# Two tile products in one 512-column matmul: high weights against high and low tokens, in the feed-forwards of 256 tokens

## Chip, cores and metric

The kernel runs on one core of a Trainium2 chip. The metric is the device time of one execution in microseconds (us), taken as the median of the runs. The profile is one profiled execution, and its span goes from the first to the last instruction.

## What is computed

Two transformer blocks run one after the other on 256 tokens of width 1024 (the first block has 256 context tokens beside them). Six feed-forwards (swiglu) lie among attention, pooling and recurrent mixers. Their core is

```
def swiglu(h, w_gate_up, w_down):
    gate, up = jnp.split(h @ w_gate_up, 2, axis=-1)
    return (jax.nn.silu(gate) * up) @ w_down
```

with `w_gate_up` of 1024 x 5632 and `w_down` of 2816 x 1024, all float32. The last feed-forward of the first block and both of the second block work on 256 tokens, the other three on 512.

## The kernel before

**Split products.** The matmuls run on operands of type float32r, which hold fewer bits than float32. Every weight and every activation is therefore cut in two: a high part (the value rounded to float32r) and a low part (what remains). A product is the sum of three matmuls that accumulate in the same PSUM columns: high weights by low tokens, low weights by high tokens, high by high. This is `mm3` (L526 to L529); the first of its two tuples `L`, `R` is the stationary operand (loaded by a LDWEIGHTS, PEld in the profile), the second is streamed. The trace names a matmul as out<-streamed,stationary.

**Weights.** All weights come as one stream of units of 128 x 2048 elements (1 MB). SP fetches a unit into one of two buffers `raw` (L2723), ScalarE writes the high part `whi` (L1221), VectorE the low part `wlo` (L1837). There are three pairs `whi`/`wlo`, so unit n+3 is cut when TensorE has finished unit n. Each engine's program calls `through()` where TensorE has finished a unit, and there the next unit is cut. The buffer `raw` is free again when its low part is written.

**Tokens.** `Hhi` and `Hlo` hold the cut activations, transposed: 8 slices k of 128 rows, up to 512 tokens wide.

**Gate and up.** `gate_up(P, N)` has 11 blocks j of 256 columns of gate and 256 of up. Stages with N = 256 are F11, G0 and G1. Their blocks 0 and 1 go another way (`part`: tokens stationary, weights streamed, then a transpose, `back`). Blocks 2 to 10 use the weights as stationary operand: a unit for gate (fills g, s = 0 and 1), then one for up (fills u), each fill 8 slices k of one `mm3` with N columns. So each stage has 9 blocks x 4 fills x 8 slices = 288 `mm3` of 256 columns, the three stages 864.

**What follows a block.** ScalarE takes the silu of each gate fill from PSUM into `XN[s]` (L1384) and frees its bank; VectorE multiplies that by the up fill from PSUM into the arena (L2091) and frees that bank. PSUM has 8 banks, given out in turn; a block takes four, each only after its former user has freed it. In the last block, ScalarE and VectorE also begin to cut the results for the down product (`part`, L1348 and L2041), which uses `Hhi[:, k, 256:512]`, so the two uses of `H` don't touch. All four engines work their instructions off in the order in which they are written out.

Of the kernel before, what the change touches and what calls it, by code (L numbers as in the profile page):

```python
# [7 lines left out]
F32R = mybir.dt.float32r  # L8
# [288 lines left out]
def build(nc, a, out):  # L297
    with ExitStack() as ctx:
        def sb(name, shape, dt=F32):
            return ctx.enter_context(nc.sbuf_tensor(name, shape, dt))  # L300
# [6 lines left out]
        raw = [sb(f"raw{i}", [128, UN]) for i in range(RAW)]  # L307
        whi = [sb(f"whi{i}", [128, UN], F32R) for i in range(CUT)]
        wlo = [sb(f"wlo{i}", [128, UN], F32R) for i in range(CUT)]
        Hhi = sb("Hhi", [128, 8, 512], F32R)  # L310
        Hlo = sb("Hlo", [128, 8, 512], F32R)
        X = sb("X", [128, 2, D])
        vec = sb("vec", [128, NVEC])
        cst = sb("cst", [128, CST["pool_c"][0]])
# [202 lines left out]
        def tensor_program(e):  # L517
# [8 lines left out]
            def mm3(o, L, R, start, stop):  # L526
                e.matmul(o, L[0], R[1], start=start, stop=False)  # L527
                e.matmul(o, L[1], R[0], start=False, stop=False)  # L528
                return e.matmul(o, L[0], R[0], start=False, stop=stop)  # L529

            def unit(k, m, ahead=0):
                n = feed.order[feed.count + ahead]
                assert units[n][1:3] == (k, m), (n, units[n][1:3], k, m)
                w.wait_ge(*V.at(("lo", n)))
                v = lambda t: t.rearrange("p (k m) -> p k m", k=k)
                return n, (v(hi_of(n)), v(lo_of(n)))
# [84 lines left out]
            def gate_up(P, N):  # L621
                nt = N // 128
                J = 1 if nt == 4 else 2
                start, got = feed.count, {}

                def part(t, u):

                    j, g = u // 2, u % 2
                    f = ("s", P, j, t)
                    if u not in got:  # L630
                        got[u] = unit(8, 256, u - (feed.count - start))
                    n, (hi, lo) = got[u]
                    if g == 0:
                        bank(f)
                    for k in range(8):
                        if u == 0:
                            ready(P, t, k, bk(f))
                        i = mm3(bk(f)[:, 256 * g:256 * g + 256],
                                (Hhi[:, k, 128 * t:128 * t + 128], Hlo[:, k, 128 * t:128 * t + 128]),
                                (hi[:, k, :], lo[:, k, :]), k == 0, k == 7)  # L640
                    names = ([f] if g else []) + ([("unit", n)] if t == nt - 1 else [])
                    if names:
                        i.then_inc(*T.up(*names))
                    if g:
                        ring.full(f)
                    if t == nt - 1:
                        through()
                        mod_steps(feed.tick())

                def back(j, p):  # L650

                    f = ("st", P, j, p)
                    b = bank(f)
                    for t in (2 * p, 2 * p + 1):
                        w.wait_ge(*V.at(("sm", P, j, t)))
                        for s in range(2):
                            o = 256 * s + 128 * (t % 2)
                            i = e.transpose(b[:, o:o + 128], SW[j, t, nt][:, 128 * s:128 * s + 128], ident())
                    i.then_inc(*T.up(f))
                    ring.full(f)  # L660

                def chunk(t):
                    part(t, 0)
                    part(t, 1)
                    if more and t == 1:
                        part(1, 2)

                more = nt == 2 and LAST[P] in GATED
                begin(P, chunk, more and (lambda: part(0, 2)))
                if nt == 2:  # L670
                    if not more:
                        part(0, 2)
                        part(1, 2)
                    back(0, 0)
                    part(0, 3)
                    part(1, 3)
                for j in range(J, NF // 2):
                    fills = [(g, P, j, s) for g in "gu" for s in range(2)]
                    bs = {f: bank(f) for f in fills}
                    for g in "gu":  # L680
                        n, (hi, lo) = unit(8, 256)
                        for s in range(2):
                            f = (g, P, j, s)
                            for k in range(8):
                                i = mm3(bs[f][:, 0:N],
                                        (hi[:, k, 128 * s:128 * s + 128], lo[:, k, 128 * s:128 * s + 128]),
                                        (Hhi[:, k, 0:N], Hlo[:, k, 0:N]), k == 0, k == 7)
                            if s == 1:
                                i.then_inc(*T.up(f, ("unit", n)))
                            else:  # L690
                                i.then_inc(*T.up(f))
                            ring.full(f)
                        through()
                        mod_steps(feed.tick())
                        if j == J and g == "g":
                            for p in range(nt // 2):
                                back(J - 1, p)
                assert len(feed.summed) < 2
# [513 lines left out]
        def scalar_program(e):  # L1212
# [137 lines left out]
            def gate_up(P, N):  # L1350
                nt = N // 128
                J = 1 if nt == 4 else 2

                def silu_tile(j, t):
                    w.wait_ge(*T.at(("s", P, j, t)))
                    e.activation(SW[j, t, nt], bk(("s", P, j, t))[:, 0:256], ACT.Silu).then_inc(*A.up(("silus", P, j, t)))

                def unit_done():
                    through()
                    mod_steps(feed.tick())  # L1360

                for t in range(nt - 1):
                    silu_tile(0, t)
                unit_done()
                silu_tile(0, nt - 1)
                unit_done()
                if nt == 2:
                    unit_done()
                    silu_tile(1, 0)
                    silu_tile(1, 1)  # L1370
                    unit_done()
                for j in range(J, NF // 2):
                    if j == NF // 2 - 1:
                        for k in range(4 if N == 256 else 1):
                            part(P, N, k)
                    if P == "F00" and j == 5:
                        for f in range(2):
                            w.wait_ge(*V.at(("rr", f)))
                            e.activation(ANGS[:, 4 + f], ANGS[:, 3], ACT.Sin).then_inc(*A.up(("sin", f)))
                    unit_done()  # L1380
                    for s in range(2):
                        w.wait_ge(*T.at(("g", P, j, s)))
                        w.wait_ge(*V.at(("mul", P, 2 * j - 2 + s)))
                        e.activation(XN[s][:, 0:N], bk(("g", P, j, s))[:, 0:N], ACT.Silu).then_inc(  # L1384
                            *A.up(("silu", P, j, s), ("free", ("g", P, j, s))))
                    if N == 512 and j == NF // 2 - 1:
                        for k in range(1, 4):
                            part(P, N, k)
                    unit_done()
# [435 lines left out]
        def vector_program(e):  # L1825
# [218 lines left out]
            def gate_up(P, N):  # L2044
# [8 lines left out]
                def back(j, p):  # L2053
# [3 lines left out]
                    if 2 * p + 2 == nt:  # L2057
                        names += [("mul", P, 2 * j), ("mul", P, 2 * j + 1)]
                    e.tensor_copy(AV[:, 2 * j:2 * j + 2, 256 * p:256 * p + 256],
                                  bk(f).rearrange("p (s t) -> p s t", s=2)).then_inc(*V.up(*names))  # L2060

                def unit_done():
                    through()
                    mod_steps(feed.tick())
# [12 lines left out]
                for j in range(J, NF // 2):  # L2077
                    if j == NF // 2 - 1:
                        for k in range(4 if N == 256 else 1):
                            part(P, N, k)  # L2080
                    if P == "F00" and j == 5:
                        rope_tables()
                    if j == J:
                        for p in range(nt // 2):
                            back(J - 1, p)
                    unit_done()
                    for s in range(2):
                        f = ("u", P, j, s)
                        w.wait_ge(*A.at(("silu", P, j, s)))
                        w.wait_ge(*T.at(f))  # L2090
                        e.tensor_tensor(AV[:, 2 * j + s, :], XN[s][:, 0:N], bk(f)[:, 0:N], ALU.mult).then_inc(  # L2091
                            *V.up(("mul", P, 2 * j + s), ("free", f)))
                    if N == 512 and j == NF // 2 - 1:
                        for k in range(1, 4):
                            part(P, N, k)
                    unit_done()
# [782 lines left out]
```

## Time and profile before

| what | value |
|---|---|
| median of 3 runs | 2510.08 us (2509.85 to 2510.18) |
| span of the profiled execution | 2507.9 us, 2.2 us under the median |
| TensorE busy (matmuls) | 2445.5 us, 98% of the span |
| VectorE busy | 1497.3 us, 60% |
| ScalarE busy | 1016.7 us, 41% |
| mean granted TensorE clock | 0.992 of full |

The page gives the span of the profiled execution and no time for it outside the span; the 2.2 us are its distance from the median. Matmuls overlap in the trace: one of 256 columns is shown with a length of about 283 ns though the next starts 120 ns later. So what one costs is read from the distance of starts, not from its length.

### The profile page before, as it was taken

The numbers are of one execution on the slowest core, as the hardware profiler recorded it, in microseconds if no ns is written. First come the engines' busy times: TensorE is split into PE (matmuls) and PEld (weight loads), VectorE is DVE, ScalarE is ACT, GpSimd is POOL, SyncE is SP. The second block draws the span as 40 slices with busy tenths as digits, with TensorE's granted clock in tenths as the row PEclk, the third lists the DMA queues.
The fourth block names the chain that finished last, engine by engine and source line by source line (L and its number), as shares of the span: only waits on it lengthen the run. The fifth ranks groups of instructions, "written<-read, shape, count | busy, mean of one in ns | idle before, by whom it ended". The sixth has DMA issues, their size and how long they took to land.

```text
span 2507.9 us, 31369 instructions
## 1 busy us (share of the span) xinstructions
PE 2445.5 (98%) x13234; PEld 2078.0 (83%) x13234; DVE 1497.3 (60%) x2150; ACT 1016.7 (41%) x1429; POOL 72.8 (3%) x82
## 2 busy tenths in 40 slices
PE   7999999999999999999999989999999999999998
PEld 4888888857888888888888859987888899887997
DVE  6778595364778496443365565456466545586544
ACT  4212225375321225322225465345555434465443
POOL 0000001200000001000000200000000000000000
PEclk9999999989999999999999999999999999999999
DMA  8556362502466363444262615554534355443553
GB/s 282 188 181 201 123 208 73 155 34 68 154 191 198 113 209 110 151 135 151 99 222 91 147 51 189 181 194 161 185 122 164 118 187 185 154 149 117 188 183 142
DMA packets 239677, 385.84 MB, mean 154 GB/s; under 512 B 8048, under 2 KB 147440, under 8 KB 239472
## 3 DMA queue, kind: packets, MB, share of 16 engines
q1 hardware_dynamic: 236176, 372.43, 45.2%
q0 software_dynamic: 3360, 11.40, 2.1%
q8 instruction: 104, 1.70, 0.3%
q14 instruction: 37, 0.30, 0.0%
HBM read 382.71 MB, written 2.99 MB: 154 GB/s over the span
## 4 chain that ended last, share of the span: by engine, by line
PE 90%; DVE 5%; ACT 3%; DMA 1%; issue 1%; SPq 0%; DVEq 0%; ACTq 0%
PE ps L527 28%; PE ps L529 28%; PE ps L528 28%; DVE wlo L1837 2%; PE ps L579 1%; PE ps L593 1%; ACT whi L1221 1%; DMA arena<-in_w_mod 1%; PE ps L843 1%; ACT arena L1457 0%; PE ps L953 0%; PE ps L938 0%; PE ps L979 0%; DVE small L2176 0%; PE ps L819 0%
## 5 line engine op out<-in xcount | busy, mean ns | idle before, releaser
L1837 DVE TENSOR_TENSOR wlo<-raw,whi 128x2048 fp32r<-128x2048 f32 x279 | 637.2, 2284 | 616.7 <-ACT whi L1221 616.5
L1221 ACT ACTIVATE whi<-raw 128x2048 fp32r<-128x2048 f32 x279 | 532.7, 1909 | 1142.9 <-PE ps L529 844.4
L527 PE MATMUL ps<-wlo,Hhi 128*128 128x512 f32 (+1 forms) x1888 | 706.4, 374 | 6.2 <-DVE Hlo L2471 3.1
L529 PE MATMUL ps<-whi,Hhi 128*128 128x512 f32 (+1 forms) x1888 | 696.4, 369 | 0.0
L528 PE MATMUL ps<-whi,Hlo 128*128 128x512 f32 (+1 forms) x1888 | 695.9, 369 | 0.0
L527 PE MATMUL ps<-Hlo,whi 128*128 128x512 f32 (+1 forms) x1896 | 642.4, 339 | 0.0
L529 PE MATMUL ps<-Hhi,whi 128*128 128x512 f32 (+1 forms) x1896 | 639.8, 337 | 0.0
L528 PE MATMUL ps<-Hhi,wlo 128*128 128x512 f32 (+1 forms) x1896 | 639.2, 337 | 0.0
L527 PEld LDWEIGHTS ps<-wlo,Hhi 128*128 128x128 f32 x1888 | 357.0, 189 | 71.5 <-issue 6.1
L529 PEld LDWEIGHTS ps<-whi,Hhi 128*128 128x128 f32 x1888 | 356.6, 189 | 59.5
L528 PEld LDWEIGHTS ps<-whi,Hlo 128*128 128x128 f32 x1888 | 357.2, 189 | 56.1
L529 PEld LDWEIGHTS ps<-Hhi,whi 128*128 128x128 f32 x1896 | 359.4, 190 | 38.1
L528 PEld LDWEIGHTS ps<-Hhi,wlo 128*128 128x128 f32 x1896 | 359.6, 190 | 36.9
L527 PEld LDWEIGHTS ps<-Hlo,whi 128*128 128x128 f32 x1896 | 359.6, 190 | 36.6
L1861 DVE SCALAR_TENSOR_TENSOR arena<-raw,sc,arena 128x512 f32<-128x512 f32 x392 | 268.8, 747 | 18.9 <-DMA raw<-in_w_mod 17.2
L2091 DVE TENSOR_TENSOR arena<-arena,ps 128x512 f32<-128x512 f32 (+1 forms) x114 | 62.3, 558 | 117.7 <-PE ps L529 117.6
L1348 ACT ACTIVATE Hhi<-arena 128x256 fp32r<-128x256 f32 (+1 forms) x129 | 58.0, 505 | 23.8 <-PE ps L529 23.8
L2041 DVE TENSOR_TENSOR Hlo<-arena,Hhi 128x256 fp32r<-128x256 f32 (+1 forms) x129 | 64.6, 550 | 0.2
L1263 ACT ACTIVATE hs<-X 128x1024 fp32r<-128x1024 f32 x22 | 23.3, 1059 | 94.1 <-DVE X L1937 42.2
L1990 DVE TENSOR_TENSOR Hlo<-arena,Hhi 128x512 fp32r<-128x512 f32 x60 | 38.8, 688 | 21.1 <-ACT Hhi L1300 20.6
L1384 ACT ACTIVATE arena<-ps 128x512 f32<-128x512 f32 (+1 forms) x114 | 49.0, 481 | 0.0
L2644 POOL TENSOR_TENSOR X<-X,arena 128x512 f32<-128x512 f32 x12 | 15.4, 1287 | 1041.9 <-DVE arena L1947 1041.9
(257 smaller groups left out, 1522.4 us busy)
## 6 DMA issues: line engine op xcount, KB each, us to landing
raw<-in_w_ffn_gate_up SPq DMA_DIRECT2D x88, 1024.0 KB, 5.1
raw<-in_w_mod SPq DMA_DIRECT2D x65, 1024.0 KB, 5.0
raw<-in_w_ffn_down SPq DMA_DIRECT2D x44, 1024.0 KB, 4.9
raw<-in_ffn_w_in SPq DMA_DIRECT2D x44, 1024.0 KB, 5.1
raw<-in_attn_w_in SPq DMA_DIRECT2D x36, 1024.0 KB, 5.1
raw<-in_ffn_w_out SPq DMA_DIRECT2D x22, 1024.0 KB, 4.9
raw<-in_w_in SPq DMA_DIRECT2D x16, 1024.0 KB, 5.0
raw<-in_mlstm_w_in SPq DMA_DIRECT2D x12, 1024.0 KB, 5.1
```

The costliest lines, as they stand in the source:

```text
L527: e.matmul(o, L[0], R[1], start=start, stop=False)
L528: e.matmul(o, L[1], R[0], start=False, stop=False)
L529: return e.matmul(o, L[0], R[0], start=False, stop=stop)
L579: i = e.matmul(b[:, 2 * k:2 * k + 2], a_[:, 128 * k:128 * k + 128], cs("pick")[:, o:o + 2], start=True, stop=True)
L1221: e.activation(hi_of(n), slot(n), ACT.Copy).then_inc(*A.up(("hi", n)))
L1348: e.activation(hi, at(ACT_AT, NF, N)[:, k, :], ACT.Copy).then_inc(*A.up(("phi", P, k)))
L1384: e.activation(XN[s][:, 0:N], bk(("g", P, j, s))[:, 0:N], ACT.Silu).then_inc(*A.up(("silu", P, j, s), ("free", ("g", P, j, s))))
L1837: e.tensor_tensor(lo_of(n), slot(n), hi_of(n).bitcast(F32), ALU.subtract).then_inc(*V.up(("lo", n)))
L1861: i = e.scalar_tensor_tensor(out=o, in0=kslot(n)[:, k, :], scalar=c, in1=o, op0=ALU.mult, op1=ALU.add)
L1990: e.tensor_tensor(Hlo[:, 4 * hb:4 * hb + 4, 128 * i:128 * i + 128], TQ[(2 * i + hb) % 4].rearrange("p (k t) -> p k t", k=4), hi.bitcast(F3 ...
L2041: e.tensor_tensor(lo, at(ACT_AT, NF, N)[:, k, :], hi.bitcast(F32), ALU.subtract).then_inc(*V.up(("plo", P, k)))
L2091: e.tensor_tensor(AV[:, 2 * j + s, :], XN[s][:, 0:N], bk(f)[:, 0:N], ALU.mult).then_inc(*V.up(("mul", P, 2 * j + s), ("free", f)))
```

## The change

`Hhi` and `Hlo` become the two halves of one tile `Hcut`. Where N is 256, `mm3_wide` takes the place of `mm3`: one matmul has the high weights stationary and streams 512 columns, 256 of the high tokens and 256 of the low, into the left and the right half of a bank; a second has the low weights stationary and streams the 256 high tokens into the right half. The block's product is then the sum of the halves. VectorE adds them with a `tensor_reduce` over pairs (`halves_sum`): for the gate into `XN[s][:, 0:256]`, from where ScalarE takes its silu in place; for the up into `XN[s][:, 256:512]`, from where the product is taken. Both fills' banks are now freed by VectorE.

```diff
-        Hhi = sb("Hhi", [128, 8, 512], F32R)
-        Hlo = sb("Hlo", [128, 8, 512], F32R)
+        Hcut = sb("Hcut", [128, 2, 8, 512], F32R)
+        Hhi, Hlo = Hcut[:, 0], Hcut[:, 1]
...
+            def mm3_wide(b, L, k, start, stop):
+
+                e.matmul(b.rearrange("p (s n) -> p s n", s=2), L[0], Hcut[:, :, k, 0:256], start=start, stop=False)
+                return e.matmul(b[:, 256:512], L[1], Hhi[:, k, 0:256], start=False, stop=stop)
...
+                                L = (hi[:, k, 128 * s:128 * s + 128], lo[:, k, 128 * s:128 * s + 128])
+                                if N == 256:
+                                    i = mm3_wide(bs[f], L, k, k == 0, k == 7)
+                                else:
+                                    i = mm3(bs[f][:, 0:N], L, (Hhi[:, k, 0:N], Hlo[:, k, 0:N]), k == 0, k == 7)
...
+                        if N == 256:
+                            w.wait_ge(*V.at(("gsum", P, j, s)))
+                            e.activation(XN[s][:, 0:N], XN[s][:, 0:N], ACT.Silu).then_inc(*A.up(("silu", P, j, s)))
+                            continue
...
+                def halves_sum(o, f):
+
+                    return e.tensor_reduce(o, bk(f).rearrange("p (s n) -> p n s", s=2), AX, ALU.add)
...
+                    if N == 256:
+                        for s in range(2):
+                            f = ("g", P, j, s)
+                            w.wait_ge(*T.at(f))
+                            w.wait_ge(*V.at(("mul", P, 2 * j - 2 + s)))
+                            halves_sum(XN[s][:, 0:256], f).then_inc(*V.up(("gsum", P, j, s), ("free", f)))
                     unit_done()
                     for s in range(2):
                         f = ("u", P, j, s)
+                        if N == 256:
+                            us = XN[s][:, 256:512]
+                            w.wait_ge(*T.at(f))
+                            halves_sum(us, f).then_inc(*V.up(("usum", P, j, s), ("free", f)))
+                            w.wait_ge(*V.at(("usum", P, j, s)))
+                            w.wait_ge(*A.at(("silu", P, j, s)))
+                            e.tensor_tensor(AV[:, 2 * j + s, :], XN[s][:, 0:N], us, ALU.mult).then_inc(
+                                *V.up(("mul", P, 2 * j + s)))
+                            continue
```

On TensorE, in the first block of this kind of stage F11, the order before is, at the seam between the gate fills s = 0 (bank ps3) and s = 1 (bank ps7):

```order
L528 MATMUL ps3<-Hhi,wlo1 128x256
L529 MATMUL ps3<-Hhi,whi1 128x256
L527 MATMUL ps7<-Hlo,whi1 128x256
L528 MATMUL ps7<-Hhi,wlo1 128x256
L529 MATMUL ps7<-Hhi,whi1 128x256
```

Each slice k has three matmuls of 256 columns. In the order after, the same stage begins so (the first row follows the last matmul of block 1):

```order
L529 MATMUL ps<-whi,Hcut 128x256
L533 MATMUL ps<-Hcut,whi 128x512 [waits vector_done,scalar_done]
L534 MATMUL ps<-Hcut,wlo 128x256
L533 MATMUL ps<-Hcut,whi 128x512
L534 MATMUL ps<-Hcut,wlo 128x256
```

There are two for each slice now, one wide and one narrow, with as many columns together as the three had.

On VectorE, at the same place, the order before has the copy of `back`, then the low parts of the units (L1837) and the products by the up fills (L2091):

```order
L2059 COPY arena<-ps 128x512 [waits matmul_done]
L1837 TENSOR_TENSOR wlo<-raw,whi 128x2048 [waits scalar_done]
L2091 TENSOR_TENSOR arena<-arena,ps 128x256 [waits matmul_done,scalar_done] x2
L1837 TENSOR_TENSOR wlo<-raw,whi 128x2048 [waits scalar_done] x2
L2091 TENSOR_TENSOR arena<-arena,ps 128x256 [waits matmul_done,scalar_done] x2
```

After the change it is (the lines of the low part and the product are now L1848 and L2116):

```order
L2070 COPY arena<-ps 128x512 [waits matmul_done]
L2075 TENSOR_REDUCE arena<-ps 128x256 [waits vector_done]
L2075 TENSOR_REDUCE arena<-ps 128x256
L1848 TENSOR_TENSOR wlo<-raw,whi 128x2048 [waits scalar_done]
L2075 TENSOR_REDUCE arena<-ps 128x256 [waits matmul_done]
L2116 TENSOR_TENSOR arena<-arena 128x256 [waits scalar_done,vector_done]
L2075 TENSOR_REDUCE arena<-ps 128x256 [waits matmul_done]
L2116 TENSOR_TENSOR arena<-arena 128x256 [waits scalar_done,vector_done]
L1848 TENSOR_TENSOR wlo<-raw,whi 128x2048 [waits scalar_done]
```

The sums of the gate fills stand ahead of the low part that follows the gate unit, and each sum of an up fill ahead of its product.

## Rows read from the trace of the kernel before

**Rows 1.** Page, busy us, share of the span, number of instructions

```profile
PE 2445.5 (98%) x13234; PEld 2078.0 (83%) x13234; DVE 1497.3 (60%) x2150; ACT 1016.7 (41%) x1429; POOL 72.8 (3%) x82
```

**Rows 2.** Page, chain that ended last, by engine and line

```profile
PE 90%; DVE 5%; ACT 3%; DMA 1%; issue 1%; SPq 0%; DVEq 0%; ACTq 0%
PE ps L527 28%; PE ps L529 28%; PE ps L528 28%; DVE wlo L1837 2%; PE ps L579 1%; PE ps L593 1%; ACT whi L1221 1%; DMA arena<-in_w_mod 1%; PE ps L843 1%; ACT arena L1457 0%; PE ps L953 0%; PE ps L938 0%; PE ps L979 0%; DVE small L2176 0%; PE ps L819 0%
```

**Rows 3.** Windows: F11 gate-up, F11 down, G0, G1; columns in the first row

```profile
core 0: us, PE busy (x) PEld busy (x) DVE busy (x) ACT busy (x) POOL busy (x), PEclk, DMA share, GB/s
1545.00:1640.00 95.00, 95.00 (x794) 95.00 (x793) 46.66 (x38) 37.13 (x39) 0.00 (x0) 1.00 0.56 183
1645.00:1695.00 50.00, 50.00 (x222) 41.42 (x222) 25.28 (x29) 23.52 (x32) 0.18 (x1) 1.00 0.56 189
2015.00:2110.00 95.00, 95.00 (x795) 95.00 (x794) 44.91 (x38) 37.16 (x37) 0.00 (x0) 1.00 0.56 181
2350.00:2440.00 90.00, 90.00 (x749) 89.87 (x749) 43.30 (x36) 34.80 (x36) 0.00 (x0) 1.00 0.55 177
```

**Rows 4.** Timeline, ScalarE, F11 gate-up: start us, length us, engine, line, [idle before <-releaser]

```profile
1565.43 1.92 ACT L1221 ACTIVATE whi<-raw 128x2048 fp32r<-128x2048 f32 x1 [3.84 <-PE ps L529]
1567.25 0.63 ACT L1384 ACTIVATE arena<-ps 128x256 f32<-128x256 f32 x2
1571.19 1.92 ACT L1221 ACTIVATE whi<-raw 128x2048 fp32r<-128x2048 f32 x1 [3.31 <-PE ps L529]
1576.95 1.92 ACT L1221 ACTIVATE whi<-raw 128x2048 fp32r<-128x2048 f32 x1 [3.84 <-PE ps L529]
```

**Rows 5.** Timeline, VectorE, F11 down: low parts of two units in turn

```profile
1647.72 2.29 DVE L1837 TENSOR_TENSOR wlo<-raw,whi 128x2048 fp32r<-128x2048 f32 x1 [2.50 <-ACT whi L1221]
1653.16 2.29 DVE L1837 TENSOR_TENSOR wlo<-raw,whi 128x2048 fp32r<-128x2048 f32 x1 [2.48 <-ACT whi L1221]
```

**Rows 6.** Timeline, TensorE, mLSTM projections: 24 matmuls with 16-column weights, then 128-column ones

```profile
2190.32 0.28 PE L527 MATMUL ps<-Hlo,whi 128*16 128x256 f32 x1
...
2193.13 0.28 PE L527 MATMUL ps<-Hlo,whi 128*128 128x256 f32 x1
...
2195.88 0.28 PE L529 MATMUL ps<-Hhi,whi 128*128 128x256 f32 x1
```

**Rows 7.** Groups by line and shape, TensorE

```profile
L527 PE MATMUL ps<-Hlo,whi 128*128 128x512 f32 x960 | 376.7, 392 | 0.0
L527 PE MATMUL ps<-Hlo,whi 128*128 128x256 f32 x928 | 263.5, 284 | 0.0
```

**Rows 8.** Groups by line and shape, VectorE and ScalarE: busy us, mean ns of one

```profile
L1837 DVE TENSOR_TENSOR wlo<-raw,whi 128x2048 fp32r<-128x2048 f32 x278 | 636.9, 2291 | 616.7 <-ACT whi L1221 616.5
L2091 DVE TENSOR_TENSOR arena<-arena,ps 128x256 f32<-128x256 f32 x54 | 22.6, 418 | 32.0 <-PE ps L529 31.8
L2176 DVE TENSOR_REDUCE small<-arena 128x1 f32<-128x512 f32 x32 | 22.0, 686 | 1.1
L2176 DVE TENSOR_REDUCE small<-ps 128x1 f32<-128x256 f32 x16 | 6.7, 418 | 0.7 <-PE ps L819 0.7
L1384 ACT ACTIVATE arena<-ps 128x256 f32<-128x256 f32 x54 | 17.1, 367 | 0.0
```

**Rows 9.** Timeline, VectorE, F11 gate-up, one block

```profile
1567.38 2.29 DVE L1837 TENSOR_TENSOR wlo<-raw,whi 128x2048 fp32r<-128x2048 f32 x1 [3.47 <-ACT whi L1221]
1569.59 0.41 DVE L2091 TENSOR_TENSOR arena<-arena,ps 128x256 f32<-128x256 f32 x1
1571.20 0.42 DVE L2091 TENSOR_TENSOR arena<-arena,ps 128x256 f32<-128x256 f32 x1 [1.20 <-PE ps L529]
1573.14 2.29 DVE L1837 TENSOR_TENSOR wlo<-raw,whi 128x2048 fp32r<-128x2048 f32 x1 [1.52 <-ACT whi L1221]
```

**Rows 10.** Page, DMA issues: KB each, us from issue to landing

```profile
raw<-in_w_ffn_gate_up SPq DMA_DIRECT2D x88, 1024.0 KB, 5.1
raw<-in_w_ffn_down SPq DMA_DIRECT2D x44, 1024.0 KB, 4.9
```

More of the change, by code:

```diff
@@ L684, in gate_up @@
                             for k in range(8):
-                                i = mm3(bs[f][:, 0:N],
-                                        (hi[:, k, 128 * s:128 * s + 128], lo[:, k, 128 * s:128 * s + 128]),
-                                        (Hhi[:, k, 0:N], Hlo[:, k, 0:N]), k == 0, k == 7)
+                                L = (hi[:, k, 128 * s:128 * s + 128], lo[:, k, 128 * s:128 * s + 128])
[3 more added lines that the diff above has]
+                                    i = mm3(bs[f][:, 0:N], L, (Hhi[:, k, 0:N], Hlo[:, k, 0:N]), k == 0, k == 7)
                             if s == 1:
```

## The prediction

> **What bounds the kernel now.** I read the page's busy shares first: TensorE has matmuls in flight for 98% of the span, VectorE works 60% of it, ScalarE 41% [rows 1]. The chain that ended last agrees: TensorE holds 90% of it, and the three lines of `mm3` hold 28% each [rows 2]. So the next look is at the stretches that the change touches, the blocks 2 to 10 of the gate-up products of F11, G0 and G1. The windows show TensorE busy in every microsecond of them, at a granted clock of 1.00, with VectorE at about half (46.66 of 95 us) and ScalarE at 39% [rows 3]. ScalarE's timeline says the same from the other side: ahead of each unit it sits idle for 3.3 to 3.8 us, and what ends that is a matmul, not a transfer [rows 4]. TensorE is the bound there, and nothing feeds it late. A change of its time per block goes straight to the end.
>
> **What a matmul costs.** Their lengths overlap, so I take distances. A unit has 48 matmuls of 256 columns; ScalarE begins the cut of a unit at 1565.43, 1571.19 and 1576.95 us, 5.76 us apart [rows 4], which is 120.0 ns each. In the down product a unit is 2 slices x 2 token tiles x 2 halves x 3 = 24 matmuls of 512 columns; the low parts stand at 1647.72 and 1653.16 us, 5.44 us apart [rows 5], which is 226.7 ns each. The count in the windows agrees to 1% (95 us for 794, 50 us for 222) [rows 3]. 256 columns more cost 106.7 ns, 0.417 ns a column. So a matmul with its own weights costs its columns plus **13.3 ns** (120.0 - 106.7, and 226.7 - 213.3 again), whether it is wide or narrow.
>
> Is that price paid for the load of weights? The projection of the gates has 24 matmuls with 16-column weights in 2193.13 - 2190.32 = 2.81 us, 117.1 ns each; the 23 distances behind them, with 128-column weights, take 2.75 us, 119.6 ns each [rows 6]. An eighth of the weights saves 2.5 ns. So the 13.3 ns are a price per matmul, of which 2.5 to 3 ns hang on the size of its weights.
>
> **TensorE after the change.** Per slice three matmuls of 256 columns become one of 512 and one of 256: 3 x 120.0 = 360.0 ns before, 226.7 + 120.0 = 346.7 ns after. The columns are the same 768; one price per matmul goes, 13.3 ns. There are 3 stages x 9 blocks x 4 fills x 8 slices = 864 of them; the trace's 928 of this form [rows 7] are these and 64 of the mLSTM projections, which stay. The sum is 864 x 13.3 ns = **11.5 us**. A block goes from 11.52 to 11.09 us.
>
> What no row shows is an operand in two pieces that lie far apart, or one matmul that writes both halves of a bank. One bound is nothing: the pieces are read like one run of 512, for 226.7 ns. The other is that each piece costs like a matmul, 2 x 120.0 ns; then all of the gain is gone. Below these, the bound is that both remaining matmuls also shed the 2.9 ns between 120.0 and 117.1, since fewer loads are in the way: 864 x 2 x 2.9 ns = 5.0 us more. I take 226.7: every 512-column matmul of the trace stands at that, with either operand streamed [rows 5, 7], and nothing there hangs on which tile is read.
>
> The Trainium skill, "TensorE: Matmul & The Clock Gate", section "Wait — 56ns, not 53.3ns?", puts the distance of warm matmuls at their columns by 2.4 GHz plus about 2.5 ns. By that the change would save 864 x 2.5 ns = 2.2 us and not 11.5 (an estimate from that page). The rows show 13.3 ns in place of the 2.5, at two widths, and they decide.
>
> **VectorE after the change.** It gets 4 `tensor_reduce` a block, 108 in all, each reading 512 elements a lane from PSUM and writing 256. The nearest rows are a reduction of 512 elements to one, 686 ns, and one of 256 from PSUM, 418 ns [rows 8]; I take 686, since it reads as much. The two products read SBUF now, at the same 418 ns. VectorE's work in a block is then 2 x 2.29 (low parts) + 2 x 0.42 + 4 x 0.69 = 8.2 us of 11.09. Before it was 5.4 of 11.52. So 74 us are added to VectorE, all beside the matmuls.
>
> Does the order hold up? Let a gate unit end at 0. The two gate sums are done by about 0.8 (the first fill's sum is early); ScalarE cuts the next unit's high part from 0 to 1.92 and then does the silus, which so find their sums ready. The low part runs from 1.95 to 4.2 us, as in the trace (1565.43 against 1567.38) [rows 4, 9]. The sum and product of up fill 0 end at 5.3, the unit's matmuls at 5.55. The sum and product of fill 1 end at 6.7, before the next low part can start (5.55 + 1.92 = 7.5). Nothing is pushed back. The low part itself is wanted two units later, at 11.09, and is ready at 4.2, so TensorE has 6.9 us of cover. Before the change VectorE stood idle in just those places, 3.47, 1.20 and 1.52 us [rows 9].
>
> **ScalarE, banks, transfers.** The silus take their input from SBUF in place of PSUM: 54 of 367 ns [rows 8], at 0.4 us or less if they grow by a tenth, and hidden. They no longer free the bank; VectorE's sum does, within 1 us of the unit's end, and that bank is next wanted a block later. SP's queue is not reordered. It must bring 1 MB per 5.55 us in place of 5.76; the down products already take one per 5.44 us with TensorE busy throughout [rows 3, 5], and a transfer lands in 5.1 us [rows 10]. At the first block of a stage the copy of `back` comes ahead of the sums and pushes the low part to about 0.7 + 0.7 + 0.7 = 2.1 us behind the unit in place of 1.95, far inside the same cover. I cost all this at nothing.
>
> **The sum.** Span 2507.9 - 11.5 = 2496.4 us; the median stands 2.2 us above the span, so 2510.1 - 11.5 = **2498.6 us**, 0.46% less.
>
> **The rivals.** *Pieces cost.* The streamed operand's two pieces, or the two targets, carry a price of their own. Nothing speaks for it but that no such matmul stands in the trace. At the full 13.3 ns the time stays at 2510.1; at half of it 2504.3.
>
> *VectorE becomes the bound.* A reduction with 256 results per lane may cost by the result, not by the element read; the reductions of the trace write one. With r for one sum, VectorE needs 5.42 + 4 r a block. It stops being hidden at r = (11.09 - 5.42) / 4 = 1.42 us, and from r = (11.52 - 5.42) / 4 = 1.53 us the kernel is slower than before. At the price of a 2048-element instruction, 2.29 us [rows 8], a block takes 14.6 us, and the 27 blocks add 27 x 3.06 = 83 us: 2593 us. Against it: 512 elements at 686 and 256 at 418 ns fit 1.05 ns for an element read plus a start. The Trainium skill, "VectorE: DVE Perf Modes", section "Rules for kernel authors", warns of `tensor_reduce` on a hot path as the slowest operation and expects one element a cycle; the 686 ns agree with that rate, and at it this rival doesn't come true.
>
> *Most of the 13.3 ns stays.* They may be paid where the streamed operand or the target changes from half to half, and only a rest of 2.5 ns (as for the small weights in [rows 6]) goes with a matmul: 864 x 2.5 ns = 2.2 us, 2507.9 us. That page of the Trainium skill would give the same time. That wide and narrow matmuls pay the same 13.3 ns speaks against it.
>
> **How the numbers follow.** The forecast has 0.80, pieces that cost 0.09 (half of it in part, half in full), VectorE as the bound 0.05, most of the price stays 0.03, and 0.03 is for a wait that I don't see, of a few us. About 0.2% (5 us) is what a measurement of this kernel can tell from no change. Faster by more than that takes the forecast and the half-priced pieces, 0.85; slower is the reduction, 0.05; within it is the rest, 0.10. The range goes from the bound below, 2510.1 - 11.5 - 5.0 = 2493.6, up to 2505, past the half-priced pieces; what lies above (the full price, the small rest, the slow reduction) has under 0.15.
>
> **What would show it.** Right: the cuts of units in these stages stand 5.55 us apart in place of 5.76, a wide and a narrow matmul together take 347 ns, and `tensor_reduce` has 108 rows near 0.69 us, with VectorE's busy time up by 74 us and idle time left ahead of every low part. Wrong, if the wide one is followed after 240 ns (pieces cost), if the sums take 1.4 us or more and matmuls wait for `wlo` (VectorE bound), or if the distances are right and the span doesn't follow, which would mean that a later stage takes the gain back.

## The result, and the profile after

| what | before | after |
|---|---|---|
| median (20 runs each, same rounds) | 2510.13 us (2508.2 to 2514.86) | 2505.57 us (2503.61 to 2508.16) |
| ratio | | 0.9981, 95% interval 0.9975 to 0.9987 |
| span of the profiled execution | 2507.9 us | 2503.7 us |
| granted clock, mean | 0.992 | 0.992 |

The kernel is faster by 4.6 us, where I had forecast 11.5. The page's first part and chain after the change, against [rows 1, 2]:

```profile
PE 2439.1 (97%) x12370; PEld 2031.6 (81%) x12370; DVE 1568.5 (63%) x2258; ACT 1019.7 (41%) x1429; POOL 72.9 (3%) x82
...
PE 88%; DVE 6%; ACT 3%; DMA 2%; issue 1%; SPq 0%; POOL 0%; DVEq 0%; ACTq 0%
```

There are 864 matmuls fewer and 108 instructions more on VectorE, whose busy time is up by 71 us. TensorE is still what the end waits for. The groups of the new or changed instructions (line, engine, out<-in, count | busy us, mean ns | idle before):

```profile
L2075 DVE TENSOR_REDUCE arena<-ps 128x256 f32<-128x512 f32 x108 | 73.7, 687 | 23.2 <-PE ps L534 23.1
L2116 DVE TENSOR_TENSOR arena<-arena 128x256 f32<-128x256 f32 x54 | 22.9, 424 | 1.9
L1391 ACT ACTIVATE arena<-arena 128x256 f32<-128x256 f32 x54 | 19.3, 402 | 0.4 <-DVE arena L2075 0.4
```

A sum costs 687 ns, against 686 in [rows 8]; the product keeps its price, the silu grew from 367 to 402 ns. VectorE's timeline over one block (against [rows 9]):

```profile
1564.53 0.69 DVE L2075 TENSOR_REDUCE arena<-ps 128x256 f32<-128x512 f32 x1 [0.76 <-PE ps L534]
1566.54 2.29 DVE L1848 TENSOR_TENSOR wlo<-raw,whi 128x2048 fp32r<-128x2048 f32 x1 [1.32 <-ACT whi L1228]
1568.74 0.68 DVE L2075 TENSOR_REDUCE arena<-ps 128x256 f32<-128x512 f32 x1
1569.46 0.42 DVE L2116 TENSOR_TENSOR arena<-arena 128x256 f32<-128x256 f32 x1
1570.18 0.69 DVE L2075 TENSOR_REDUCE arena<-ps 128x256 f32<-128x512 f32 x1 [0.29 <-PE ps L534]
1570.90 0.42 DVE L2116 TENSOR_TENSOR arena<-arena 128x256 f32<-128x256 f32 x1
1572.19 2.29 DVE L1848 TENSOR_TENSOR wlo<-raw,whi 128x2048 fp32r<-128x2048 f32 x1 [0.86 <-ACT whi L1228]
```

The low parts still wait for ScalarE (1.32 and 0.86 us) and the sums for TensorE, as worked out. So the place to look is TensorE's pace. ScalarE's timeline, units in a row (against [rows 4]):

```profile
1570.24 1.92 ACT L1228 ACTIVATE whi<-raw 128x2048 fp32r<-128x2048 f32 x1 [3.12 <-PE ps L534]
...
1598.51 1.91 ACT L1228 ACTIVATE whi<-raw 128x2048 fp32r<-128x2048 f32 x1 [3.74 <-PE ps L534]
```

Five units lie between these two, 28.27 us, so 5.654 us each where 5.76 was before and 5.55 forecast. A unit has 16 pairs of a wide and a narrow matmul: **353.3 ns a pair**, not 346.7. TensorE's own timeline has the pairs so:

```profile
1566.09 0.40 PE L533 MATMUL ps<-Hcut,whi 128*128 128x512 f32 x1
1566.33 0.28 PE L534 MATMUL ps<-Hcut,wlo 128*128 128x256 f32 x1
1566.45 0.40 PE L533 MATMUL ps<-Hcut,whi 128*128 128x512 f32 x1
1566.68 0.28 PE L534 MATMUL ps<-Hcut,wlo 128*128 128x256 f32 x1
1566.80 0.40 PE L533 MATMUL ps<-Hcut,whi 128*128 128x512 f32 x1
```

These rows are printed to 10 ns, and the pattern repeats after three pairs (1060 ns), so a mean of printed distances keeps their rounding. With the starts in whole ns, as the trace holds them, it is 236.0 ns from wide to narrow and 117.3 ns from narrow to wide (means of 240 distances each in F11), 9.3 more and 2.7 less than the forecast's 226.7 and 120.0. Half of the expected gain is missing here. The pace gives a saving of 864 x 6.7 ns = 5.8 us, ratio 0.9977, which lies in the measured interval. The spans of the two profiled executions differ by less, 4.2 us. By the starts of the same matmuls on TensorE, the changed kernel is 4.2 us ahead at one place of the mLSTM stage (2235.42 us before, 2231.22 after) and 2.7 us ahead a few matmuls on (2237.99 before, 2235.33 after). Its chain has this between them (start us, length us):

```profile
2232.98 0.43 PE ps L528
2233.41 0.43 PE ps L529
...
2235.11 0.38 PE ps L527
2235.49 0.23 PE ps L528
```

and the windows of that place, after and then before (PE busy, clock, DMA share, GB/s):

```profile
2228.00:2232.00 4.00, 2.09 (x14) 0.99 0.45 121
2232.00:2236.00 4.00, 4.00 (x11) 0.59 0.38 145
```

```profile
2232.00:2236.00 4.00, 2.19 (x17) 1.00 0.37 86
2236.00:2240.00 4.00, 4.00 (x20) 1.00 0.45 176
```

In both executions TensorE idles for half of a 4 us slice of this view. In the profiled execution of the changed kernel the granted clock is then 0.59 in the next slice: for most of it the lower level (1.2 GHz), at which matmuls of 512 columns follow each other after 430 ns in place of 230. In that of the kernel before it stays at 1.00, the upper level (2.4 GHz). That stage holds none of the changed instructions.

### The profile page after: what moved, and what is told of

Same layout as the page of the kernel before. It is cut to its first block, busy times and chain, and to the rows that moved or that the text cites. A ratio compares the mean times of both kernels' runs of the same rounds, so it can differ in the third digit from the quotient of the medians.

```text
span 2503.7 us, 29742 instructions
## 1 busy us (share of the span) xinstructions
PE 2439.1 (97%) x12370; PEld 2031.6 (81%) x12370; DVE 1568.5 (63%) x2258; ACT 1019.7 (41%) x1429; POOL 72.9 (3%) x82
## 4 chain that ended last, share of the span: by engine, by line
PE 88%; DVE 6%; ACT 3%; DMA 2%; issue 1%; SPq 0%; POOL 0%; DVEq 0%; ACTq 0%
PE ps L527 23%; PE ps L529 23%; PE ps L528 23%; PE ps L533 8%; PE ps L534 4%; DVE wlo L1848 2%; PE ps L598 1%; PE ps L584 1%; ACT whi L1228 1%; DMA arena<-rpbs 1%; DMA arena<-in_w_mod 1%; PE ps L850 1%; ACT arena L1468 0%; PE ps L960 0%; PE ps L986 0%
## 5 line engine op out<-in xcount | busy, mean ns | idle before, releaser
L1848 DVE TENSOR_TENSOR wlo<-raw,whi 128x2048 fp32r<-128x2048 f32 x279 | 637.0, 2283 | 542.5 <-ACT whi L1228 542.3
L527 PE MATMUL ps<-wlo,Hcut 128*128 128x512 f32 (+1 forms) x1888 | 706.4, 374 | 5.3 <-DVE Hcut L2501 3.1
L529 PE MATMUL ps<-whi,Hcut 128*128 128x512 f32 (+1 forms) x1888 | 696.5, 369 | 0.0
L528 PE MATMUL ps<-whi,Hcut 128*128 128x512 f32 (+1 forms) x1888 | 696.0, 369 | 0.0
L527 PEld LDWEIGHTS ps<-wlo,Hcut 128*128 128x128 f32 x1888 | 357.4, 189 | 70.6 <-issue 6.6
L529 PEld LDWEIGHTS ps<-whi,Hcut 128*128 128x128 f32 x1888 | 357.0, 189 | 59.9
L528 PEld LDWEIGHTS ps<-whi,Hcut 128*128 128x128 f32 x1888 | 357.4, 189 | 56.7
L527 PE MATMUL ps<-Hcut,whi 128*128 128x512 f32 (+1 forms) x1032 | 396.7, 384 | 0.0
L529 PE MATMUL ps<-Hcut,whi 128*128 128x512 f32 (+1 forms) x1032 | 394.4, 382 | 0.0
L528 PE MATMUL ps<-Hcut,wlo 128*128 128x512 f32 (+1 forms) x1032 | 393.8, 382 | 0.0
L533 PE MATMUL ps<-Hcut,whi 128*128 128x512 f32 x864 | 305.8, 399 | 0.0
L534 PE MATMUL ps<-Hcut,wlo 128*128 128x256 f32 x864 | 242.7, 281 | 0.0
L529 PEld LDWEIGHTS ps<-Hcut,whi 128*128 128x128 f32 x1032 | 193.2, 187 | 38.2
L528 PEld LDWEIGHTS ps<-Hcut,wlo 128*128 128x128 f32 x1032 | 193.4, 187 | 37.0
L527 PEld LDWEIGHTS ps<-Hcut,whi 128*128 128x128 f32 x1032 | 193.3, 187 | 36.6
L533 PEld LDWEIGHTS ps<-Hcut,whi 128*128 128x128 f32 x864 | 162.4, 188 | 40.3
L534 PEld LDWEIGHTS ps<-Hcut,wlo 128*128 128x128 f32 x864 | 163.2, 189 | 0.0
L2075 DVE TENSOR_REDUCE arena<-ps 128x256 f32<-128x512 f32 x108 | 73.7, 687 | 23.2 <-PE ps L534 23.1
```

The costliest lines, as they stand in the source:

```text
L533: e.matmul(b.rearrange("p (s n) -> p s n", s=2), L[0], Hcut[:, :, k, 0:256], start=start, stop=False)
L534: return e.matmul(b[:, 256:512], L[1], Hhi[:, k, 0:256], start=False, stop=stop)
L1848: e.tensor_tensor(lo_of(n), slot(n), hi_of(n).bitcast(F32), ALU.subtract).then_inc(*V.up(("lo", n)))
L2075: return e.tensor_reduce(o, bk(f).rearrange("p (s n) -> p n s", s=2), AX, ALU.add)
```

## The experiments

The forecast named pieces of the operand as the rival that costs half of the price, and its time, 2504.3, is near the measured one. So that was tested first. "Changed kernel" is the kernel after the change; all ratios are to the kernel before, on the same chip.

**Tokens laid out side by side.** The high part of a slice lies at `Hcut[:, 0, k, 0:256]`, its low part at `Hcut[:, 0, k, 256:512]`; the down product's operands use `Hcut[:, 1]` in the same way.

```diff
-                e.matmul(b.rearrange("p (s n) -> p s n", s=2), L[0], Hcut[:, :, k, 0:256], start=start, stop=False)
+                e.matmul(b, L[0], Hcut[:, 0, k, :], start=start, stop=False)
```

> The changed kernel with the tokens laid out so that the high and the low part of a slice are neighbours: the wide matmul streams one run of 512 columns. The target, the matmuls, the sums and the order are those of the changed kernel. There a wide and a narrow matmul take 353.3 ns together and a unit 5.65 us, where I had forecast 346.7 ns and 5.55. PIECES (the streamed operand in two pieces costs 6.7 ns): the pair takes 346.7 ns, a unit 5.55 us, a block 11.09 us, and the median falls by 864 x 6.7 ns = 5.8 us against the changed kernel, to about 2499.8. SEQUENCE (what costs is a wide matmul next to a narrow one, or a narrow one that adds into half of the columns just written; the operand has no part in it): the pair stays at 353.3 ns, the median at about 2505.6.

Measured: 2507.92 us against 2512.14, ratio 0.9984 (0.9975 to 0.9993). ScalarE's timeline:

```profile
1566.17 1.92 ACT L1239 ACTIVATE whi<-raw 128x2048 fp32r<-128x2048 f32 x1 [3.73 <-PE ps L546]
...
1594.44 1.92 ACT L1239 ACTIVATE whi<-raw 128x2048 fp32r<-128x2048 f32 x1 [3.13 <-PE ps L546]
```

Five units take 28.27 us, 353.3 ns a pair, with one contiguous run of 512 columns. The pieces don't cost.

**Pieces nearer to each other.**

```diff
-        Hcut = sb("Hcut", [128, 2, 8, 512], F32R)
-        Hhi, Hlo = Hcut[:, 0], Hcut[:, 1]
+        Hcut = sb("Hcut", [128, 8, 2, 512], F32R)
+        Hhi, Hlo = Hcut[:, :, 0], Hcut[:, :, 1]
...
-                e.matmul(b.rearrange("p (s n) -> p s n", s=2), L[0], Hcut[:, :, k, 0:256], start=start, stop=False)
+                e.matmul(b.rearrange("p (s n) -> p s n", s=2), L[0], Hcut[:, k, :, 0:256], start=start, stop=False)
```

> The changed kernel with another layout of the cut tokens: the two pieces of the streamed operand start 2 KB apart in place of 16 KB, and are still two. PIECES: nothing changes, 353.3 ns for a pair, about 2505.6 us. DISTANCE (the jump of 16 KB costs, not the second piece as such): the pair falls toward 346.7 ns and the median to about 2499.8. SEQUENCE: nothing changes.

Measured: 2506.62 us, ratio 0.9978 (0.9969 to 0.9987); a unit takes 5.65 us. Distance has no part in it.

**Four pieces.**

```diff
-                e.matmul(b.rearrange("p (s n) -> p s n", s=2), L[0], Hcut[:, :, k, 0:256], start=start, stop=False)
+                e.matmul(b.rearrange("p (s a n) -> p s a n", s=2, a=2), L[0], Hcut[:, :, k - k % 2:k - k % 2 + 2, 0:128], start=start, stop=False)
```

> The changed kernel, but the wide matmul streams its 512 columns in four pieces of 128 (two from the slice and two from its neighbour slice, so the feed-forwards compute something else). PIECES with a price for each further piece: 6.7 ns for the second, so 20 ns for four; the pair takes 366.7 ns, a block 11.73 us, 27 blocks 11.5 us more than the changed kernel: about 2517. PIECES with one price for any operand that is not one run: 353.3 ns and about 2505.6. SEQUENCE: 353.3 ns and about 2505.6.

Measured: 2507.25 us, ratio 0.9979 (0.9970 to 0.9988); 5.65 us a unit. With one, two and four pieces the pair is the same, so that rival is out though its time was close.

**Three narrow ones, sums kept.**

```diff
-                e.matmul(b.rearrange("p (s n) -> p s n", s=2), L[0], Hcut[:, :, k, 0:256], start=start, stop=False)
+                e.matmul(b[:, 0:256], L[0], Hhi[:, k, 0:256], start=start, stop=False)
+                e.matmul(b[:, 256:512], L[0], Hlo[:, k, 0:256], start=False, stop=False)
```

> The changed kernel with the wide matmul taken apart again: high weights by high tokens into the left half, high weights by low tokens into the right half, low weights by high tokens into the right half, 256 columns each. VectorE's sums, ScalarE's silu from SBUF and the freeing of the banks stay as in the changed kernel. What is measured is what the sums alone cost. HIDDEN (my forecast): a triple takes 360.0 ns and a block 11.52 us as before the change, and the median is that of the kernel before, 2510.1 us. SUMS COST (the part of the missing gain that the pair's 353.3 ns doesn't explain, 1.2 us of the medians, comes from VectorE's side): about 2511.3 us.

Measured: 2512.38 us against 2512.14, ratio 1.0001 (0.9992 to 1.0010). The 108 sums are there (73.7 us), and a unit takes 5.76 us:

```profile
1568.28 1.92 ACT L1229 ACTIVATE whi<-raw 128x2048 fp32r<-128x2048 f32 x1 [3.84 <-PE ps L535]
1574.04 1.92 ACT L1229 ACTIVATE whi<-raw 128x2048 fp32r<-128x2048 f32 x1 [3.23 <-PE ps L535]
```

The absolute value of the expectation doesn't hold, since the kernel before itself ran 2 us longer on this chip; the ratio does. VectorE's side costs nothing that can be measured, to some 2 us by the interval. The profiled execution of this kernel, which has the pace of the kernel before, also has a lower clock in the mLSTM stage, and the kernel before has not:

```profile
2236.00:2240.00 4.00, 2.46 (x9) 0.86 0.79 262
2240.00:2244.00 4.00, 4.00 (x18) 0.71 0.11 7
```

So the clock can fall there without any wide matmul.

**Eight wide, then eight narrow.** The matmuls of a fill in another order (each is written out in place of `mm3_wide`).

```diff
...
+                                for k in range(8):
+                                    e.matmul(bs[f].rearrange("p (s n) -> p s n", s=2), hi[:, k, c],
+                                             Hcut[:, :, k, 0:256], start=k == 0, stop=False)
+                                for k in range(8):
+                                    i = e.matmul(bs[f][:, 256:512], lo[:, k, c], Hhi[:, k, 0:256], start=False,
+                                                 stop=k == 7)
```

> The changed kernel with the 16 matmuls of a fill in another order: first the 8 wide ones of its slices, then the 8 narrow ones. The same operands, targets and counts. The layout and the pieces have been shown to cost nothing, and the pair of wide and narrow stays at 353.3 ns. CHANGE OF WIDTH (a wide matmul followed by a narrow one, or the reverse, costs 6.7 ns a time): of 8 such pairs a fill keeps one, so a fill takes 8 x 346.7 + 6.7 = 2780 ns in place of 2827, a unit 5.56 us in place of 5.65, and the median falls by 108 x 46.7 ns = 5.0 us against the changed kernel (ratio to the kernel before about 0.9961). WIDE ONES COST MORE HERE (whoever comes next; 233.3 ns each for some reason of their own): a unit stays at 5.65 us and the ratio at about 0.998.

Measured: 2499.77 us against 2510.16, ratio 0.9961 (0.9949 to 0.9974). The timelines of ScalarE and of TensorE:

```profile
1570.21 1.92 ACT L1233 ACTIVATE whi<-raw 128x2048 fp32r<-128x2048 f32 x1 [3.06 <-PE ps L698]
...
1586.97 1.92 ACT L1233 ACTIVATE whi<-raw 128x2048 fp32r<-128x2048 f32 x1 [3.67 <-PE ps L698]
```

```profile
1564.37 2.00 PE L695 MATMUL ps<-Hcut,whi 128*128 128x512 f32 x8
1566.21 1.12 PE L698 MATMUL ps<-Hcut,wlo 128*128 128x256 f32 x8
1567.16 1.09 PE L695 MATMUL ps<-Hcut,whi 128*128 128x512 f32 x4
```

A unit takes 5.587 us, 349.2 ns a pair. The order of the same matmuls is worth 4.1 ns a pair; the simple rule had said 5.8. Eight wide ones take 1.84 us, 230 ns each, eight narrow ones 0.95 us, 119 ns each. The starts in the trace (some 90 fills in the three stages) show more: behind a narrow one, the eight wide ones of a fill are followed after some 234, 236, 228, 232 and 231 ns, and only the last three after 227; the first two narrow ones after 113 and 119, the others after 120. So a change of width reaches beyond the matmul next to it.

**Two by two.** The same with groups of two slices.

```diff
...
+                                for k0 in range(0, 8, 2):
+                                    for k in (k0, k0 + 1):
...
+                                    for k in (k0, k0 + 1):
```

> As the grouped kernel, with groups of two: wide, wide, narrow, narrow. CHANGE OF WIDTH: four places a fill where a wide one is followed by a narrow one, so 4 x 6.7 = 26.7 ns over 2773; a fill takes 2800 ns, a unit 5.60 us, halfway between the changed and the grouped kernel; ratio about 0.997. WIDE ONES COST MORE HERE: 5.65 us.

Measured: 2501.17 us, ratio 0.9965 (0.9952 to 0.9978).

```profile
1570.75 1.92 ACT L1234 ACTIVATE whi<-raw 128x2048 fp32r<-128x2048 f32 x1 [3.04 <-PE ps L699]
...
1587.47 1.92 ACT L1234 ACTIVATE whi<-raw 128x2048 fp32r<-128x2048 f32 x1 [3.66 <-PE ps L699]
```

```profile
1576.53 0.40 PE L699 MATMUL ps<-Hcut,wlo 128*128 128x256 f32 x2
1576.76 0.63 PE L696 MATMUL ps<-Hcut,whi 128*128 128x512 f32 x2
1577.23 0.39 PE L699 MATMUL ps<-Hcut,wlo 128*128 128x256 f32 x2
```

A unit takes 5.573 us, 348.3 ns a pair: less than with groups of eight, where a price per change of width would have given 350. Two wide ones take 467 ns, and two narrow ones 230, which is less than 2 x 120. So what a matmul takes depends on what stands around it, but not as one price for each change of width.

**Left half.**

```diff
-                return e.matmul(b[:, 256:512], L[1], Hhi[:, k, 0:256], start=False, stop=stop)
+                return e.matmul(b[:, 0:256], L[1], Hhi[:, k, 0:256], start=False, stop=stop)
```

> The changed kernel, but the narrow matmul adds into the left half of the bank, which the wide one wrote first, and not into the right half, which it wrote last; the sum of the halves is the same. CHANGE OF WIDTH: nothing changes, a unit takes 5.65 us. RIGHT HALF (the narrow one, or the wide one behind it, waits because it writes columns that have only just been written, or because its target does not start where the bank starts): the unit falls to 5.55 us.

Measured once: 2505.57 us, a unit 5.65 us. Which half is written makes no difference.

**The changed kernel and the two-by-two order once more.** Neither has an edit.

> The changed kernel itself, on the same chip and in the same rounds as the two-by-two order and the kernel before, so that the three can be compared. From the pace of a unit (5.653 us against 5.76) the 54 units of these stages save 54 x 0.107 = 5.8 us, ratio 0.9977; the first measurement gave 0.9981 with an interval of 0.9975 to 0.9987. If the sums, the banks or a later stage take something back for good, the ratio stays above 0.9977; if the rest was the chance of where the clock falls, it comes to lie around 0.9977.

> The order wide, wide, narrow, narrow once more, against the changed kernel on the same chip. Its trace has a unit at 5.573 us, against 5.653: 54 x 0.080 = 4.3 us less than the changed kernel, ratio to the kernel before 0.9960. If the pace of the units is all that counts, it is that; if something else goes with the order, it is not.

Measured on one chip, where the kernel before takes 2510.45 us: the changed kernel 2504.11 us, ratio 0.9978 (0.9969 to 0.9987); two by two 2498.80 us, ratio 0.9959 (0.9945 to 0.9972). Both are what the pace of a unit gives, 0.9977 and 0.9960. Nothing is taken back later. In this profiled execution of the changed kernel the clock stays up in the mLSTM stage, after the same half-idle slice (columns as in [rows 3]):

```profile
2228.00:2232.00 4.00, 2.06 (x14) 1.54 (x12) 3.93 (x16) 1.58 (x6) 0.00 (x0) 1.00 0.45 134
2232.00:2236.00 4.00, 4.00 (x21) 3.41 (x21) 3.93 (x10) 3.58 (x7) 0.00 (x0) 1.00 0.35 133
```

Here the span is 2502.2 us, 5.7 under that of the kernel before, as the pace has it. So the fall of the clock goes with an execution, not with the kernel.

**A narrower narrow matmul.**

```diff
-                return e.matmul(b[:, 256:512], L[1], Hhi[:, k, 0:256], start=False, stop=stop)
+                return e.matmul(b[:, 256:384], L[1], Hhi[:, k, 0:128], start=False, stop=stop)
```

> The changed kernel, but the narrow matmul streams only 128 of the 256 high tokens (the product of the low weights is left out for the others, so the output is not the reference's). STREAM (what a matmul takes is its columns plus a price): the distance from the narrow one to the next wide one falls from 120 to about 67 ns (128 columns less 53 ns), a pair to 300 ns and a unit to 4.80 us. LOAD (the next matmul can't start before its 128-column weights are loaded, and that load begins when the narrow one starts): the distance stays near 110 to 120 ns, the pair near 345 to 353 ns and the unit at 5.5 to 5.65 us, though a sixth of the columns is gone.

Measured once: 2494.56 us, a unit 5.44 us, 340.0 ns a pair. Half of the narrow one's columns, 53.3 ns, are gone, and the pair lost 13.3. That lies between the two guesses (300, and 345 to 353), nearer to LOAD, though the distance from the narrow one to the wide one fell to 60 ns, where LOAD had 110 to 120. TensorE's timeline with its loads (PEld):

```profile
1566.01 0.22 PE L534 MATMUL ps<-Hcut,wlo 128*128 128x128 f32 x1
1566.01 0.19 PEld L533 LDWEIGHTS ps<-Hcut,whi 128*128 128x128 f32 x1
1566.07 0.44 PE L533 MATMUL ps<-Hcut,whi 128*128 128x512 f32 x1
1566.12 0.19 PEld L534 LDWEIGHTS ps<-Hcut,wlo 128*128 128x128 f32 x1
1566.35 0.22 PE L534 MATMUL ps<-Hcut,wlo 128*128 128x128 f32 x1
1566.35 0.19 PEld L533 LDWEIGHTS ps<-Hcut,whi 128*128 128x128 f32 x1
```

The load for the wide matmul starts with the narrow one, at 1566.01 and 1566.35, and the next load follows 0.11 us later. The wide matmul, shown from 1566.07 on, takes until 1566.35, 280 ns, before its successor starts, though its columns need 213; as I read it, its record begins before its weights are all there. A load of about 110 ns and the wide one's 213.3 make 323; 17 more make the 340.

The Trainium skill, "TensorE: Matmul & The Clock Gate", section "LDWEIGHTS (loading the stationary operand)", puts a load at its number of columns by 1.2 GHz, which is 106.7 ns for 128 (an estimate from that page). The trace agrees in the 0.11 us between the starts of two loads that follow each other; the row of a single load is 0.19 us long.

**A narrow matmul of 192 columns.** The same line with `b[:, 256:448]` and `Hhi[:, k, 0:192]`.

> The changed kernel with a narrow matmul of 192 of the 256 high tokens (the product of the low weights is left out for the others). With 128 columns a unit took 5.44 us, 340.0 ns a pair, 13.3 ns less than with 256, though 53.3 ns of columns were gone. FLOOR (the load of the wide matmul's weights takes about 107 ns beside the narrow one and can't begin before it, so a narrow matmul under some 256 columns gives the pair 340 ns whatever its width): 340.0 ns and a unit of 5.44 us again. SLOPE (the pair falls evenly with the narrow one's columns, 13.3 ns for 128 of them): 346.7 ns and 5.55 us. STREAM (columns count in full down to 192): 326.7 ns and 5.23 us.

Measured once: 2499.52 us, and in ScalarE's timeline

```profile
1569.85 1.92 ACT L1228 ACTIVATE whi<-raw 128x2048 fp32r<-128x2048 f32 x1 [2.98 <-PE ps L534]
...
1597.40 1.92 ACT L1228 ACTIVATE whi<-raw 128x2048 fp32r<-128x2048 f32 x1 [3.60 <-PE ps L534]
```

five units in 27.55 us, 344.4 ns a pair. With 128, 192 and 256 columns the pair takes 340.0, 344.4 and 353.3 ns. STREAM is out at both points. It is neither a flat floor nor an even slope: the first 64 columns more cost 4.4 ns, the next 64 cost 8.9. The narrow one's columns (53, 80, 107 ns) come near the some 110 ns of a load there; that the load is the reason is argued from this, as no run changed the load.

**Order of the weights**, in the kernel before.

```diff
                 e.matmul(o, L[0], R[1], start=start, stop=False)
-                e.matmul(o, L[1], R[0], start=False, stop=False)
-                return e.matmul(o, L[0], R[0], start=False, stop=stop)
+                e.matmul(o, L[0], R[0], start=False, stop=False)
+                return e.matmul(o, L[1], R[0], start=False, stop=stop)
```

> The kernel before with one line of mm3 moved: high weights by low tokens, high by high, low by high, in place of high-low, low-high, high-high. All widths are equal within a product; what changes is that the stationary operand of two matmuls in a row is the same slice. ORDER OF WIDTHS (only the neighbour's width matters): 120.0 and 226.7 ns stay, and the median is that of the kernel before. ORDER OF WEIGHTS (in the grouped kernels each matmul has a neighbour with weights from the same tile, and that is what made them faster): the distances fall by up to 4 ns in all 5672 products' three matmuls, so by some 20 to 60 us.

Measured: 2510.28 us, ratio 1.0003 (0.9994 to 1.0012), 5.76 us a unit in the gate-up products and 5.44 in the down products. The expectation's 5672 products are too many: the trace has 3808 of `mm3`, so 4 ns a matmul would be 46 us, and none of it is there. Between matmuls of equal width it makes no difference that two in a row use the same slice of weights; so it is unlikely to be what made the grouped kernels faster, though with mixed widths it wasn't run.

## Why the prediction was wrong

**The bound, the place, the direction: right.** TensorE sets the end before and after, the time of a unit in the three stages goes straight into the median, and the kernel became faster.

**VectorE, ScalarE, banks, transfers: right.** The sums cost 687 ns for 686 forecast, 73.7 us in all for 74; the three-narrow kernel shows that this side costs nothing (1.0001, to some 2 us). The rival in which VectorE becomes the bound had its deciding point at 1.42 us a sum and is out by the measured price.

**The step that failed: "The columns are the same 768; one price per matmul goes, 13.3 ns."** The terms of the sum 226.7 + 120.0 were mis-sized: 226.7 ns was taken from stretches in which all matmuls have 512 columns, 120.0 from stretches of 256, and in turn they take 236.0 and 117.3. A pair came to 353.3 ns and not 346.7, so 864 times 6.7 ns were saved and not 13.3: 5.8 us of 11.5. The two rows that I had fitted were both of equal neighbours, and from two such rows I took it that the price belongs to the matmul. The runs show that it belongs to the sequence (why is open): the same 16 matmuls of a fill take 2827, 2794 and 2787 ns in three orders.

**The bounds.** I had said that nothing hangs on which operand is read, and that was right (one, two and four pieces, two layouts, either half). The doubt that widened the range sat at the pieces; at the neighbour it was missing. The rival "pieces cost" at half price gave 2504.3, near the measured 2505.6, for a reason that three runs exclude; its sign, a wide matmul followed after 240 ns, nearly came true as well (236.0), also with the operand in one run. The range ended at 2505, and the two measurements of the changed kernel, 2505.6 and 2504.1, lie on either side of it with one and the same pace.

**"An eighth of the weights saves 2.5 ns. So the 13.3 ns are a price per matmul": the reading was too short.** It showed what a small load gives back at 256 columns, and not that the load is out of the way. At that width the columns take 107 ns and a 128-column load about 110, and each runs beside the other; so the narrow matmuls may stand just where the load becomes the bound, which isn't shown.

**The rival of 2.5 ns per matmul**, for which the prediction also had a figure of the Trainium skill, is out for this kernel: the changed kernel saves 6.7 ns a slice, and the rival's 2507.9 us are a ratio of 0.9991, outside both measured intervals.

**Open.** Why the pair takes 353.3, 349.2 or 348.3 ns by its order isn't settled. That it has to do with loads beside matmuls is only suggested, by the narrower ones (340.0 and 344.4 ns, one execution each). No kernel was run with smaller weights in these stages. The 1.2 us between the pace (5.8) and the first pair of medians (4.6) are within that pair's interval, which is 3.3 to 6.3 us; the second measurement gave the full 0.9978. The 1.5 us by which the spans of the changed kernel's two profiled executions differ are lost in the mLSTM stage, where one has the lower clock and the other has not (at the same matmuls the second stays 4.2 us ahead).

**A version that beats both.** The two-by-two order takes 2498.80 us where the kernel before takes 2510.45 and the changed kernel 2504.11: 0.9959 (0.9945 to 0.9972), with the same instructions in another order.

## What to carry to other kernels

The distance between matmuls of one width is not a price that can be carried into a mix of widths; look for a stretch with the same sequence of widths, or keep some per cent of a matmul's time as a bound. Where wide and narrow matmuls accumulate into one bank, try them in groups: the order is free, and here it gave 4.3 us by the pace, on top of the 5.8 us of the change. Time that VectorE spends in its idle stretches is free as long as its work per block, and the place of each step in its queue, leave the step that TensorE waits for untouched.

## What the runs showed of the hardware

- A 512-column matmul with its own 128-column weights is followed after 226.7 ns in long stretches of its like, one of 256 columns after 120.0. In turn they take 236.0 and 117.3 ns, 353.3 a pair; two wide and two narrow ones in turn take 696.6 ns, 10 ns less than twice a pair.
- After eight narrow ones, it takes five wide ones (234, 236, 228, 232, 231 ns) until the distance is 227 ns again.
- Beside a wide one, few of a narrow matmul's columns count: 128, 192 and 256 columns give 340.0, 344.4 and 353.3 ns a pair, though 128 columns are 53.3 ns.
- Beside narrow ones, a streamed operand in one, two or four pieces, 2 KB or 16 KB apart, costs the same.
- A `tensor_reduce` of 512 elements in PSUM to 256 sums of two takes 687 ns, as one that writes a single result: it goes by the elements read.
- After the same half-idle 4 us in the mLSTM stage, the granted clock stayed at 1.00 (2.4 GHz) in one profiled execution of the changed kernel and fell to the lower level (1.2 GHz; 0.59 as the mean of 4 us) in another, which lost 1.5 us there.
